# Sampled sparse attention: the keys' norm moves from the raw keys to the score rows

**Profiler page.** The page is one execution under the profiler, slowest core; times in us unless marked ns, Lnnn a source line. Parts: engine busy times, 40 slices in busy tenths (PEclk is TensorE's granted clock), DMA queues, the critical chain, the costliest instruction groups (busy, mean ns, idle before and its releaser), DMA issues. The chain is left out here.

```text
span 3365.9 us, 56416 instructions
## 1 busy us (share of the span) xinstructions
PE 3157.9 (94%) x23837; PEld 2963.2 (88%) x23837; DVE 1588.1 (47%) x1611; ACT 1258.4 (37%) x1270; POOL 269.3 (8%) x214
## 2 busy tenths in 40 slices
PE   7999999985789999999999999958899999999999
PEld 6898999863479999999999999845499999999999
DVE  5643344466544444334443444664635443344433
ACT  5432245354643433233432433244124332333322
POOL 0000000027920000000000000024100000000000
PEclk9999999988999999999999999978799999999999
DMA  6556444247744454455544445204654554555543
GB/s 221 163 165 208 139 156 133 96 143 238 245 159 151 155 167 166 163 164 167 168 164 163 153 163 164 96 26 160 224 168 139 166 169 165 163 164 166 169 165 129
DMA packets 317566, 541.98 MB, mean 161 GB/s; under 512 B 18277, under 2 KB 115551, under 8 KB 316136
## 3 DMA queue, kind: packets, MB, share of 16 engines
q1 hardware_dynamic: 316728, 534.45, 48.6%
q10 hardware_dynamic: 624, 4.46, 0.3%
HBM read 519.59 MB, written 27.55 MB: 163 GB/s over the span
## 5 line engine op out<-in xcount | busy, mean ns | idle before, releaser
L551 DVE TENSOR_TENSOR project_weights_low<-ring_x,project_weights_high 128x2048 fp32r<-128x2048 f32 x344 | 788.5, 2292 | 1182.2 <-ACT project_weights_high L454 1182.1
L454 ACT ACTIVATE project_weights_high<-ring_x 128x2048 fp32r<-128x2048 f32 x344 | 658.8, 1915 | 1251.8 <-PE project_banks L382 1251.8
L380 PE MATMUL project_banks<-high,project_weights_high 128*128 128x288 f32 x2560 | 761.4, 297 | 27.6 <-DVE project_weights_low L541 23.8
L381 PE MATMUL project_banks<-low,project_weights_high 128*128 128x288 f32 x2560 | 760.0, 297 | 0.0
L382 PE MATMUL project_banks<-high,project_weights_low 128*128 128x288 f32 x2560 | 759.7, 297 | 0.0
L380 PE MATMUL project_banks<-up_high,project_weights_high 128*128 128x288 f32 x2048 | 605.4, 296 | 0.0
L381 PE MATMUL project_banks<-up_low,project_weights_high 128*128 128x288 f32 x2048 | 605.2, 296 | 0.0
L382 PE MATMUL project_banks<-up_high,project_weights_low 128*128 128x288 f32 x2048 | 605.1, 295 | 0.0
L380 PEld LDWEIGHTS project_banks<-high,project_weights_high 128*128 128x128 f32 x2560 | 486.6, 190 | 29.3 <-DVE project_weights_low L541 24.5
L381 PEld LDWEIGHTS project_banks<-low,project_weights_high 128*128 128x128 f32 x2560 | 486.2, 190 | 0.0
L382 PEld LDWEIGHTS project_banks<-high,project_weights_low 128*128 128x128 f32 x2560 | 485.1, 190 | 0.0
(11 more groups left out here) (519 smaller groups left out, 3023.6 us busy)
## 6 DMA issues: line engine op xcount, KB each, us to landing
ring_x<-in_w_up_dram SPq DMA_DIRECT2D x128, 1024.0 KB, 5.5
ring_x<-in_w_down_dram SPq DMA_DIRECT2D x128, 1024.0 KB, 5.0
ring_x<-in_gla_w_in_dram SPq DMA_DIRECT2D x40, 1024.0 KB, 5.0
h<-in_cache_nsa_kv_dram SPq DMA_DIRECT2D x256, 128.0 KB, 2.4
ring_x<-in_w_out_dram SPq DMA_DIRECT2D x32, 1024.0 KB, 5.0
ring_x<-in_nsa_w_in_dram SPq DMA_DIRECT2D x28, 1024.0 KB, 5.1
ring_x<-in_w_mem_kv_dram SPq DMA_DIRECT2D x16, 1024.0 KB, 5.4
sp_keys_values<-in_cache_nsa_kv_dram SPq DMA_DIRECT2D x64, 256.0 KB, 3.9
```

The costliest lines, as they stand in the source:

```text
L380: nc.tensor.matmul(bank, w_high, moving_high[:, kt], start=(kt == 0), stop=False)
L381: nc.tensor.matmul(bank, w_high, moving_low[:, kt], start=False, stop=False)
L454: nc.scalar.activation(weights_high[:, c % 2], g.ring[:, c % RING], ACT.Copy).then_inc(rounded, 1)
L551: nc.vector.tensor_tensor(weights_low[:, c % 2], g.ring[:, c % RING], weights_high[:, c % 2].bitcast(F32), ALU.subtract).then_inc(split, 1)
```

**Starting point.**

| | before |
|---|---|
| median of 3 runs | 3368.33 us |
| the profiled execution's time | 3367.7 us |
| its span | 3365.9 us |
| granted TensorE clock, mean | 0.963 |
| TensorE matmul busy over the span | 94% |
| VectorE, ScalarE, GpSimd busy over the span | 47%, 37%, 8% |
| the sampled stage: first load issued | at 768.42 us |
| the sampled stage: last half's copies start | at 946.20 us |
| in that stretch of 177.78 us: TensorE, VectorE, ScalarE, GpSimd busy | 120.66, 110.44, 106.35, 150.90 us |
| in that stretch: granted clock, DMA share | 0.87, 0.79 |
| last write of the sampled outputs starts | at 968.32 us |

**Task.**

```python
def rms_norm(x, g):
    xf = x.astype(jnp.float32)
    y = xf * lax.rsqrt(jnp.mean(xf * xf, axis=-1, keepdims=True) + EPS)
    return (y * g.astype(jnp.float32)).astype(x.dtype)
...
    ks = jnp.pad(rms_norm(rows[:, :, 2], g_k[1]), ((0, 0), (0, pad), (0, 0), (0, 0)))
    vs = jnp.pad(rows[:, :, 3], ((0, 0), (0, pad), (0, 0), (0, 0)))
...
        s = (jnp.einsum('bqghd,bgqkd->bghqk', qb, kg).astype(jnp.float32) * scale
             + group_bias(table, t5_bucket(dist)))
        p = masked_softmax(s, valid[:, :, None])
```

**Patch.** Raw keys are turned and copied without the gain. GpSimd squares the turned keys, TensorE multiplies the squares by ones into a bank with the same rows as the scores, ScalarE takes the square root of this bank once per chunk, and VectorE inverts it and multiplies it into the scores; the bias is added by an operation of its own. The gains are applied to the queries once. A bank of PSUM is shared by the outputs and their turned form, and the group sums use a bank of `t_ps`.

```diff
-        squares = [g.mem_k[0][:].rearrange("p h k -> p (h k)"), g.mem_v[0][:].rearrange("p t n -> p (t n)")]
-        ss = sb("ss", [P, TOTAL, CHUNK_PAGES * GROUPS])
-        exponent = sb("exponent", [P, CHUNK_PAGES * GROUPS])
+        squares = g.mem_k[0][:].rearrange("p h k -> p (h k)").rearrange("p (h n) -> p h n", h=GROUPS)
+        key_rms = g.mem_v[0][:].rearrange("p t n -> p (t n)").rearrange("p (a n) -> p a n", a=2)
+        q_selected = sb("q_selected", [P, PAIRS, P])
...
-        small_ps = ps("small_ps", [P, 512])
-        o_ps = ps("o_ps", [P, 512])
+        norm_ps = ps("norm_ps", [P, 512])
+        out_ps = ps("out_ps", [P, 512])
+        o_ps, turned_o_ps = out_ps[:, 0:HD], out_ps[:, HD:2 * HD]
+        group_ps = t_ps[:, 1]
...
-            nc.gpsimd.memset(exponent[:], -0.5)
             for n in range(TOTAL):
-                pool.wait_ge(k_summed, n + 1)
-                nc.gpsimd.tensor_scalar(ss[:, n], ss[:, n], 1.0 / HD, EPS, ALU.mult, ALU.add).then_inc(k_mean, 1)
-                pool.wait_ge(k_mean, n + 1)
-                nc.gpsimd.tensor_tensor(ss[:, n], ss[:, n], exponent[:], ALU.pow).then_inc(k_inverse, 1)
-                pool.wait_ge(k_inverse, n + 1)
-                k = keys[n].rearrange("p q (g d) -> p (q g) d", g=GROUPS)
-                nc.gpsimd.tensor_tensor(k, k, ss[:, n].unsqueeze(2).to_broadcast([P, CHUNK_PAGES * GROUPS, HD]),
-                                        ALU.mult).then_inc(k_scaled, 1)
+                for h in range(GROUPS):
+                    pool.wait_ge(k_copied[h], n + 1)
+
+                    wait(pool, k_summed[h], n)
+                    k = turned_k[:, n % 2, h]
+                    nc.gpsimd.tensor_tensor(squares[:, h], k, k, ALU.mult).then_inc(k_squared[h], 1)
...
-                pe.wait_ge(k_scaled, n + 1)
+                pe.wait_ge(loaded[n % V_SLOTS], loaded_by(n))
...
+                pe.wait_ge(q_gained, 1 if c < CHUNKS else 2)
+                q = q_selected if c < CHUNKS else g.q_sampled
 
                 wait(pe, s_taken, chunk - 1)
                 for h in range(GROUPS):
                     pe.wait_ge(k_copied[h], n + 1)
                     rows = slice(32 * (2 * b + h), 32 * (2 * b + h) + 32)
-                    mm = nc.tensor.matmul(s_ps[rows, chunk % 2], g.q_sampled[:, t, rows], turned_k[:, n % 2, h],
+                    mm = nc.tensor.matmul(s_ps[rows, chunk % 2], q[:, t, rows], turned_k[:, n % 2, h],
                                           start=True, stop=True)
                 mm.then_inc(half_scored, 1)
+
+            def sum_keys(n):
+
+                wait(pe, k_root, n // 2)
+                for h in range(GROUPS):
+                    pe.wait_ge(k_squared[h], n + 1)
+                    rows = slice(32 * (2 * (n % 2) + h), 32 * (2 * (n % 2) + h) + 32)
+                    nc.tensor.matmul(norm_ps[rows], g.ones[:, 0:32], squares[:, h], start=True, stop=True
+                                     ).then_inc(k_summed[h], 1)
 
...
+                    yield k + 0.5
+                    if in_range(k - 1):
+                        sum_keys(k - 1)
...
-            def square(n):
-                act.wait_ge(loaded[n % V_SLOTS], loaded_by(n))
-
-                wait(act, k_summed, n - 1)
-                nc.scalar.activation(squares[n % 2], keys[n].rearrange("p q n -> p (q n)"), ACT.Square
-                                     ).then_inc(k_squared, 1)
-
             def copy_keys(n):
-                gk = VEC["nsa_g_k"] + (1 if n % HALVES < 2 * CHUNKS else 2)
 
                 wait(act, half_scored, n - 1)
                 for h in range(GROUPS):
+                    wait(act, k_squared[h], n - 1)
                     act.wait_ge(k_turned, GROUPS * n + h + 1)
-                    nc.scalar.activation(turned_k[:, n % 2, h], k_ps[:, h], ACT.Copy, scale=g.vec[:, gk:gk + 1]
-                                         ).then_inc(k_copied[h], 1)
+                    nc.scalar.activation(turned_k[:, n % 2, h], k_ps[:, h], ACT.Copy).then_inc(k_copied[h], 1)
+
+            def key_root(chunk):
+                for h in range(GROUPS):
+                    act.wait_ge(k_summed[h], 2 * chunk + 2)
+
+                wait(act, s_taken, chunk - 1)
+                nc.scalar.activation(key_rms[:, chunk % 2], norm_ps[:], ACT.Sqrt, bias=EPS, scale=1.0 / HD
+                                     ).then_inc(k_root, 1)
 
             def front():
+                gains = VEC["nsa_g_k"]
+                nc.scalar.activation(q_selected[:], g.q_sampled[:], ACT.Copy, scale=g.vec[:, gains + 1:gains + 2]
+                                     ).then_inc(q_gained, 1)
+                act.wait_ge(small_scored, 1)
+                act.wait_ge(q_gained, 1)
+                nc.scalar.activation(g.q_sampled[:], g.q_sampled[:], ACT.Copy, scale=g.vec[:, gains + 2:gains + 3]
+                                     ).then_inc(q_gained, 1)
...
-                    if in_range(k + 2):
-                        square(k + 2)
                     if in_range(k):
                         copy_keys(k)
+                    yield k + 0.6
+                    if k % 2 == 0 and in_range(k - 2):
+                        key_root((k - 2) // 2)
...
-            def sum_squares(n):
-
-                dve.wait_ge(k_squared, n + 1)
-                nc.vector.tensor_reduce(ss[:, n], squares[n % 2].rearrange("p (c d) -> p c d", d=HD), AX_X, ALU.add
-                                        ).then_inc(k_summed, 1)
-
             def take_scores(chunk):
                 t, c = divmod(chunk, CH)
                 dve.wait_ge(half_scored, 2 * chunk + 2)
@@ -2282,33 +2299,35 @@
 
                     wait(dve, p_turned, (t - 1) * SETS)
                 to = s[:, t % 2]
-                bank = s_ps[:, chunk % 2]
-                first, cols = (S_SEL + c * 512, 512) if c < CHUNKS else (S_WIN, 512)
+                inverse = key_rms[:, chunk % 2]
+                dve.wait_ge(k_root, chunk + 1)
+                linked(nc.vector.reciprocal(inverse, inverse))
+                first = S_SEL + c * 512 if c < CHUNKS else S_WIN
+                cols = 512
+                nc.vector.scalar_tensor_tensor(to[:, first:first + 512], s_ps[:, chunk % 2], q_scale(t), inverse,
+                                               ALU.mult, ALU.mult).then_inc(s_taken, 1)
+                dve.wait_ge(s_taken, chunk + 1)
                 if c == CHUNKS:
                     nc.vector.tensor_copy(to[:, S_WIN_NEW:S_COLS], s_new[:, t, 1])
-                    last = nc.vector.scalar_tensor_tensor(to[:, S_WIN:S_WIN + 512], bank, q_scale(t), win_bias[:],
-                                                          ALU.mult, ALU.add)
+                    linked(nc.vector.tensor_tensor(to[:, S_WIN:S_WIN + 512], to[:, S_WIN:S_WIN + 512], win_bias[:],
+                                                   ALU.add))
                     cols += NEW
                 else:
                     wide = 8 if c < CHUNKS - 1 else 6
                     if wide < 8:
                         nc.vector.tensor_copy(to[:, S_SEL_NEW:S_WIN], s_new[:, t, 0])
-                        nc.vector.scalar_tensor_tensor(to[:, S_SEL_NEW - P:S_SEL_NEW], bank[:, 512 - P:512], q_scale(t),
-                                                       near_bias[:, t], ALU.mult, ALU.add)
+                        nc.vector.tensor_tensor(to[:, S_SEL_NEW - P:S_SEL_NEW], to[:, S_SEL_NEW - P:S_SEL_NEW],
+                                                near_bias[:, t], ALU.add)
                         cols += NEW
-                    last = nc.vector.scalar_tensor_tensor(
-                        to[:, first:first + wide * SEL_LEN].rearrange("p (n k) -> p n k", k=SEL_LEN),
-                        bank[:, 0:wide * SEL_LEN].rearrange("p (n k) -> p n k", k=SEL_LEN), q_scale(t),
-                        sel_bias[:, t, c * 8:c * 8 + wide].unsqueeze(2).to_broadcast([P, wide, SEL_LEN]), ALU.mult, ALU.add)
-                last.then_inc(s_taken, 1)
-                dve.wait_ge(s_taken, chunk + 1)
+                    blocks = to[:, first:first + wide * SEL_LEN].rearrange("p (n k) -> p n k", k=SEL_LEN)
+                    linked(nc.vector.tensor_tensor(
+                        blocks, blocks, sel_bias[:, t, c * 8:c * 8 + wide].unsqueeze(2).to_broadcast(
+                            [P, wide, SEL_LEN]), ALU.add))
                 linked(nc.vector.tensor_reduce(chunk_max[:, t % 2, c:c + 1], to[:, first:first + cols], AX_X, ALU.max))
 
             def all_keys():
                 for k in ticks():
                     yield k
-                    if in_range(k + 2):
-                        sum_squares(k + 2)
                     if k % 2 and in_range(k - 2):
                         take_scores((k - 3) // 2)
 
@@ -2332,7 +2351,7 @@
                     yield tail(t, 5.9)
                     dve.wait_ge(multiplied, (t + 1) * SETS)
 
-                    nc.vector.tensor_copy(o[:, at], o_ps[:, 0:HD]).then_inc(o_taken, 1)
```

(25 more changed lines are left out.)

**Forecast.** The prediction took GpSimd's key scaling to bound the sampled stage, with the feed just behind. Its terms, -6 - 21 + 15 + 8, gave -4 us, most of it lost to in-order coupling: 3366 us, range 3350 to 3384.

**Effect.** Change in run time: +0.36%.

The changed kernel took 3380.98 us (median of 7 runs, 3374.56 to 3384.83) against 3368.95 us before (7 runs): a ratio of 1.0036, 95% interval 1.0026 to 1.0046, so it is slower by 12 us. The profiled execution after took 3375.82 us with a span of 3374.0 us, near the low end of its seven.

The account below looks back on a forecast made before the run.

Parts of the forecast that it names:

- faster by a little: Whole kernel: 3366 us predicted, a net -4 us; chances faster 0.38, same 0.35, slower 0.27.
- The kernel is bound by GpSimd: Sampled stage: GpSimd's key scaling, starting every 3.97 us, sets the pace and TensorE waits; the feed is just behind, 3.64 us.
- The front, -6 us: Start of the sampled stage: the first turn no longer waits for the norm, saving 6 us.
- The chain from last key to last output, +8 us: Last pair: sums, root, table load, inversion and bias lengthen the chain from last key to end by about 8 us.
- The stalls ahead of the exponentials, +15 us: First three pairs: ScalarE's longer in-order wait for the last chunk and two table loads cost 5 us each, 15 us.
- The two table loads: First three pairs: two loads come with each change between square root and exponential, counted within the 5 us per pair.
- some 4 us longer: Ahead of the exponentials: ScalarE, idle 1.98 us there before, will idle some 4 us longer waiting for the last chunk.
- Forty halves at 3.7 instead of 4.24 ... save about 21 us: Sampled stage: TensorE's turn, scores, sums and output share take 3.7 us a half, like the feed, saving about 21 us.
- The way to a slower kernel, 3384 us: Sampled stage: VectorE's 5.6 us per chunk plus old work and in-order waits keep halves at 4.2 us; stalls add; slower 0.27.

**Why the prediction was wrong.**

Forecast was 3366 us, 3350 to 3384, with faster by a little as the likeliest; measured was 3380.98 against 3368.95 us, slower by 12 us (ratio 1.0036, 1.0026 to 1.0046). That lies inside the stated range, but on the other side of no change than the forecast. The main cause is that the work taken off GpSimd was replaced by work on two engines that became the limits themselves: an inversion of 128x512 on VectorE per chunk, 3.35 us each, which ScalarE waits for ahead of every pair's exponentials and which lies in the last chain; and two 512-column matmuls per half on TensorE. Without the inversion the kernel takes 3364.9 us (ratio to before 0.9992), with the two matmuls cut to 32 columns 3369.39 us (1.0006), with both edits 3345.02 us (0.9934). Either edit alone about cancels the loss.

The stage handles 40 halves, ten for each of four pairs of sequences. In four halves of a pair the outputs of the pair before are multiplied as well; a half without them is called plain. For each of the first three pairs one half holds the stall: ScalarE waits there for the maximum, computes the exponentials and copies no keys meanwhile.

- **"The kernel is bound by GpSimd": right for the plain halves only.** GpSimd was busy for 16.48 of 17.63 us in five of them. In four halves with outputs it was TensorE, with 16.82 of 17.63 us against GpSimd's 14.46.
- **The front, -6 us: right.** The first copy of keys started 7.4 us earlier (783.13 to 775.75).
- **The chain from last key to last output, +8 us: right.** It went from 21.40 to 30.68 us, +9.3; 7.9 of it lies ahead of the maximum, and the rest behind it, where TensorE was busy for 12.90 us with the 206 matmuls that took 11.52 before, at a granted clock of 0.62 against 0.70.
- **The stalls ahead of the exponentials, +15 us: right in kind, too large.** The three halves took 6.93, 6.95 and 5.06 us before and 11.64, 9.06 and 9.06 now, +10.8 us. The two table loads that were in this term cost next to nothing: with the square root replaced by a function that needs no load, the kernel took 3379.59 us (ratio to before 1.0040, against 1.0036 with the loads). And "some 4 us longer" was added to a wait of 1.98 us that was mostly not VectorE's chain: 1.80 us of it were one operation on 128x2, drawn out beside GpSimd's scaling of the keys (rows in the last section), and the change takes that scaling away. The wait in this place became 3.92 us.
- **"Forty halves at 3.7 instead of 4.24 ... save about 21 us": this is the step that failed.** Outside of the stalls the keys' flow saved 2.8 us. The mean of 4.24 us held the stalls, which the sum then priced by themselves; without those three halves it was 4.00 us before and 3.93 now, from the first to the last key copy. And 3.7 was too little for TensorE, which was busy for 40.12 us in the second pair's ten halves, 4.0 a half, after 31.29 us before. It also spread the output work evenly over ten halves. All of it lies in four: they took 17.63, 17.63 and 17.01 us with TensorE nearly full (16.82 us in the second), so the sums came on top: 20.98, 20.23 and 19.99 us, +8.9 us. The halves up to the first stall saved 6.9 us (46.46 to 39.60) and the later plain halves 4.8 us. With the two sums cut to 32 columns the second pair's four went back to 17.59 us.
- **The way to a slower kernel, 3384 us: near in size, not in its mechanism.** It had the half stay at 4.2 us because of VectorE; the plain half went down to 3.11 us, and leaving the inversion out did not change it (15.56 against 15.57 us for five). VectorE's price is paid at the pair's end. That the time came near 3384 us is luck.

Added up in the profiled executions: -7.4 at the front, -6.9 and -4.8 in the plain halves, +10.8 in the stalls, +8.9 in the halves with outputs and +9.3 in the last chain are +9.9 us. The other 2 us of the measured 12 lie within what the rest of the kernel varies by from one execution to the next (below).

**What to carry to other kernels.**

Before giving the limiting engine's work to others, make the table by stretch, not by stage: where an engine's work is bunched, what is added to it costs its full length there, however idle the engine is on average. An engine that runs in order and waits for a result once per group turns a longer chain on another engine into a stall of all; count the chain up to that wait. And when two new costs sit on two engines that take turns in being the limit, leaving out one shows less than it costs, since the other then holds the time; only leaving out both showed what the two cost together (34 us by the timed runs, where the single ones gave 15 and 10; 32, 17 and 9 us in the profiled stage).

**What the runs showed of the hardware.**

VectorE's inversion took 3.35 us for 128x512 and its bias addition 0.69 us for the same size, 4.9 times less. The Trainium skill, VectorE: DVE Perf Modes, "First, the fixed hardware budget", says that the reciprocal is an iterative divide with a repeat count of 8; no run here shows the repeat count, and 4.9 is for the whole instruction.

A table load took 1.28 us, as the Trainium skill, ScalarE: Activation LUTs, "What ACT_TABLE_LOAD costs", has it. The Trainium skill adds there a drain of about 1.38 us per switch; here the load at 873.68 us began as the copies ended (872.60 + 1.06) and the root followed 0.01 us after it, so no such time shows.

GpSimd's and VectorE's work took longer beside each other. In the changed kernel two squares took 3.04 us at 873.25 instead of 2.04, while VectorE's scaling of 128x2080 beside them took 2.06 us. That scaling had a mean of 1.87 us in the stage, and its last, at 962.80 with GpSimd idle, took 1.30 us. In the kernel before, the negation of the maxima shows it best:

```profile
873.07 1.89 POOL L2018 TENSOR_TENSOR ring_x<-ring_x,sp_ss 128x1024 f32<-128x1024 f32 x1
873.19 1.80 DVE L2321 TENSOR_SCALAR sp_neg_max<-sp_neg_max 128x2 f32<-128x2 f32 x1
...
915.26 0.17 DVE L2321 TENSOR_SCALAR sp_neg_max<-sp_neg_max 128x2 f32<-128x2 f32 x1
915.26 1.92 POOL L2018 TENSOR_TENSOR ring_x<-ring_x,sp_ss 128x1024 f32<-128x1024 f32 x1
```

It began 0.12 us behind GpSimd's product and ended 0.03 us behind it; a pair later it began together with the product and took 0.17 us. The first pair's was like the second's (1.83 us). Since the exponentials wait for this operation, it made up most of their wait in these two pairs (1.96 and 1.98 us), and in the changed kernel it took 0.17 us for every pair. That GpSimd's work is the cause is read from the times; no run took it away by itself.

The rest of the kernel varies from one execution to the next. From the last sampled output to the end of the span, six profiled executions took 2398.3 (before), 2396.4 (changed), 2405.5 (no inversion), 2395.3 (short sums), 2403.0 (both) and 2399.9 us (no table loads) through the same instructions. The two longest, without the inversion and with both edits, had a granted clock of 0.62 in a stretch of 20 us around the end of the linear attention's scores, and the other four 0.83. Without the inversion:

```profile
2312.00:2332.00 20.00, 13.76 (x158) 10.39 (x159) 1.92 (x6) 1.39 (x5) 4.42 (x5) 0.62 0.46 153
```

With the short sums:

```profile
2320.30:2340.30 20.00, 14.16 (x173) 10.68 (x173) 1.97 (x6) 4.04 (x13) 5.98 (x7) 0.83 0.54 182
```

Why the clock differs there, and how much of the time hangs on it, was not tried. For a change of 10 us it means that one span says little, and that stretches of the stage and many timed runs have to be read together.
